# Projecting the indexer queries once for all tiles, with heads packed on partition groups, and 16 bisection steps in place of 18

### What does this kernel compute?

```python
u = _rmsnorm(h, norm1_g[l])
q, c, iq, ik, iw, pv, gates = jnp.split(u @ w_in[l], split_at, axis=-1)
iq = iq.reshape(B, T, IDX_HEADS, IDX_DIM)          # 8 heads of 32
# for each block of 128 queries (qi, qw) against all keys:
rel = jax.nn.relu(jnp.einsum('bqhd,bsd->bqhs', qi, ik))
score = jnp.einsum('bqhs,bqh->bqs', rel, qw)
score = jnp.where(admissible[None], score, -jnp.inf)
_, sel = lax.top_k(score, k_top)                    # k_top = 256
# softmax attention over the selected keys follows
```

### What was edited?

The projection of the index queries leaves the tiles. In the projection stage, 12 groups of 8 matmuls of 512 columns compute it for all tokens; a group holds three heads (the last one two), which land on partitions 0-31, 32-63 and 64-95 of `iqT_all`. The index key weights are loaded three times side by side, so that `ikT` stands on the same three partition groups. In stage A, head h reads group h // 3 at partition 32 * (h % 3). The weights are loaded at the start instead of ahead of the attention. NIT goes from 18 to 16.

```diff
-NIT = 18
+NIT = 16
...
+        iqT_all = carve('R1', BF16, [P, 3, TX])
...
-        wik = carve('R2', BF16, [P, KC, 32])
+        wik = carve('R2', BF16, [P, KC, 96])
+        w_iq2 = carve('R2', BF16, [P, KC, 256])
...
-        pg.dma('pool', wik, win_p[:, :, 896:928], writes=[B('wik')])
+        for r_ in range(3):
+            pg.dma('pool', wik[:, :, 32 * r_:32 * r_ + 32], win_p[:, :, 896:928], writes=[B('wik', r_)])
+        pg.dma('pool', w_iq2, win_p[:, :, 640:896], writes=[B('w_iq2')])
...
-                    last = e.matmul(banks[bk][0:32, 0:n], lhsT=wik[:, kc, :], rhs=uT[:, kc, c0:c1],
+                    last = e.matmul(banks[bk][0:96, 0:n], lhsT=wik[:, kc, :], rhs=uT[:, kc, c0:c1],
...
-            evac_copy(ikT[0:32, c0:c1], banks[bk][0:32, 0:n], [PB[bk]], [B('ikT', bi)])
+            evac_copy(ikT[0:96, c0:c1], banks[bk][0:96, 0:n], [PB[bk]], [B('ikT', bi)])
+        for g in range(3):
+            M = 96 if g < 2 else 64
+            for b in range(4):
+                bk = nxt('gen', allb)
+                c0 = 16 + 512 * b
+
+                def mmi(e, bk=bk, g=g, M=M, c0=c0):
+                    last = None
+                    for kc in range(KC):
+                        last = e.matmul(banks[bk][0:M, 0:512], lhsT=w_iq2[:, kc, 96 * g:96 * g + M],
+                                        rhs=uT[:, kc, c0:c0 + 512], start=(kc == 0), stop=(kc == KC - 1))
+                    return last
+                pg.op('pe', mmi, reads=uT_bufs(c0, c0 + 512) + [B('w_iq2')], writes=[PB[bk]])
+                evac_copy(iqT_all[0:M, g, 512 * b:512 * (b + 1)], banks[bk][0:M, 0:512], [PB[bk]], [B('iqT_all', g, b)])
...
-            pg.dma('pool', w_iq, win_p[:, :, 640:896], writes=[B('w_iq')])
...
-            for half in range(2):
-                bk = nxt('rot4', ROT4)
-
-                def mm(e, bk=bk, half=half, qc=qc):
-                    last = None
-                    for hh in range(4):
-                        h = 4 * half + hh
-                        for kc in range(KC):
-                            last = e.matmul(banks[bk][0:32, hh * 128:(hh + 1) * 128],
-                                            lhsT=w_iq[:, kc, 32 * h:32 * h + 32], rhs=uT[:, kc, qc:qc + 128],
-                                            start=(kc == 0), stop=(kc == KC - 1))
-                    return last
-                pg.op('pe', mm, reads=ub + [B('w_iq')], writes=[PB[bk]])
-                act_copy(iqT_t[0:32, 4 * half:4 * half + 4, :],
-                         banks[bk][0:32, 0:512].rearrange("p (a b) -> p a b", a=4),
-                         [PB[bk]], [B('iqT_t', half)])
...
-                    pg.op('pe', lambda e, bx=bx, h=h, c0=c0, c1=c1, n=n: e.matmul(
-                        banks[bx][:, 0:n], lhsT=iqT_t[0:32, h, :], rhs=ikT[0:32, c0:c1], start=True, stop=True),
-                        reads=[B('iqT_t', h // 4)] + ikb, writes=[PB[bx]])
+                    g_, a_ = h // 3, h % 3
+                    pg.op('pe', lambda e, bx=bx, g_=g_, a_=a_, c0=c0, c1=c1, n=n: e.matmul(
+                        banks[bx][:, 0:n], lhsT=iqT_all[32 * a_:32 * a_ + 32, g_, 128 * j:128 * (j + 1)],
+                        rhs=ikT[32 * a_:32 * a_ + 32, c0:c1], start=True, stop=True),
+                        reads=[B('iqT_all', g_, j // 4)] + ikb, writes=[PB[bx]])
```

More of the change, by code:

```diff
@@ L488, in mm @@
                 for kc in range(KC):
-                    last = e.matmul(banks[bk][0:32, 0:n], lhsT=wik[:, kc, :], rhs=uT[:, kc, c0:c1],
+                    last = e.matmul(banks[bk][0:96, 0:n], lhsT=wik[:, kc, :], rhs=uT[:, kc, c0:c1],
                                     start=(kc == 0), stop=(kc == KC - 1))
                 return last
-            pg.op('pe', mm, reads=uT_bufs(c0, c1) + [B('wik')], writes=[PB[bk]])
-            evac_copy(ikT[0:32, c0:c1], banks[bk][0:32, 0:n], [PB[bk]], [B('ikT', bi)])
+            pg.op('pe', mm, reads=uT_bufs(c0, c1) + [B('wik', 0), B('wik', 1), B('wik', 2)], writes=[PB[bk]])
+            evac_copy(ikT[0:96, c0:c1], banks[bk][0:96, 0:n], [PB[bk]], [B('ikT', bi)])
[12 more added lines that the diff above has]
+                evac_copy(iqT_all[0:M, g, 512 * b:512 * (b + 1)], banks[bk][0:M, 0:512], [PB[bk]], [B('iqT_all', g, b)])
         for m in range(4):
```

### What did one profiled run look like?

How to read it: one execution, slowest core, us unless ns; L and a number is a source line. 1 busy time by engine, 2 the same in 40 slices (tenths; PEclk the granted TensorE clock), 3 DMA queues, 4 the chain that set the end, 5 groups by cost and what they waited for, 6 DMA issues and landing times.

```text
span 3193.2 us, 38482 instructions; the slowest of 8 cores (3179.7 to 3193.2 us)
## 1 busy us (share of the span) xinstructions
PE 2590.0 (81%) x12117; PEld 1043.2 (33%) x12117; DVE 1677.9 (53%) x3041; ACT 853.0 (27%) x1686; POOL 118.7 (4%) x148
## 2 busy tenths in 40 slices
PE   1355687888888776896369999999999999999994
PEld 1224333333333222343223333333333333333331
DVE  2234776767666730332345565565565565465465
ACT  3313455555555553221211101101101100100103
POOL 0050000000000000000000000000000000000000
PEclk9976777668777787998589999999999999999997
DMA  5001000000000003105031121121121121121112
GB/s 110 26 1 24 1 1 1 1 1 1 1 1 1 1 1 53 18 9 126 14 66 33 27 40 34 27 40 34 27 40 34 27 40 34 27 41 33 27 20 106
DMA packets 43379, 91.73 MB, mean 29 GB/s; under 512 B 10496, under 2 KB 18176, under 8 KB 43184
## 3 DMA queue, kind: packets, MB, share of 16 engines
q0 software_dynamic: 34272, 62.23, 12.4%
q1 hardware_dynamic: 8912, 27.04, 2.6%
HBM read 143.09 MB, written 8.39 MB: 47 GB/s over the span
## 4 chain that ended last, share of the span: by engine, by line
PE 74%; DVE 10%; issue 7%; ACT 4%; DMA 4%; POOL 1%; DVEq 0%; ACTq 0%; SPq 0%; POOLq 0%
PE ps L1173 28%; PE ps L1191 11%; PE ps L1193 7%; PE ps L687 4%; PE ps L673 4%; DVE R L774 4%; PE ps L994 3%; PE ps L652 2%; PE ps L852 2%; PE ps L1045 2%; PE ps L836 1%; PE ps L837 1%; PE ps L853 1%; DMA R<-w_in 1%; PE ps L708 1%
## 5 line engine op out<-in xcount | busy, mean ns | idle before, releaser
L1173 PE MATMUL ps<-R 128*128 128x512 bf16 x4096 | 890.9, 379 | 21.5 <-DMA R<-w_eg 21.3
L1196 DVE SCALAR_TENSOR_TENSOR R<-ps,R 128x512 f32<-128x512 f32 x1024 | 676.9, 742 | 0.0
L1173 PEld LDWEIGHTS ps<-R 128*128 128x128 bf16 x4096 | 400.8, 98 | 506.1 <-issue 24.2
L1183 DVE TENSOR_TENSOR R<-R,ps 128x512 bf16<-128x512 f32 x256 | 175.9, 687 | 689.5 <-PE ps L1173 686.2
L1181 ACT ACTIVATE R<-ps 128x512 f32<-128x512 f32 x256 | 152.9, 597 | 1349.5 <-PE ps L1173 1349.5
L1191 PE MATMUL ps<-R 128*128 128x512 bf16 x1024 | 385.5, 376 | 57.8 <-DVE R L1196 0.4
L774 DVE TENSOR_SCALAR_CACHE_REDUCE R<-R 128x144 bf16<-128x144 f32 (+15 forms) x288 | 392.0, 1361 | 34.2 <-DVE R L782 2.2
L1193 PE MATMUL ps<-R 128*128 128x512 bf16 x1024 | 386.3, 377 | 0.0
L840 ACT ACTIVATE R<-ps,R 128x512 bf16<-128x512 f32 x304 | 208.0, 686 | 189.6 <-PE ps L837 187.2
L1191 PEld LDWEIGHTS ps<-R 128*128 128x128 bf16 x1024 | 98.1, 96 | 487.2 <-issue 472.1
L677 ACT ACTIVATE R<-ps 128x512 bf16<-128x512 f32 (+4 forms) x448 | 170.7, 432 | 78.2 <-PE ps L673 76.7
(11 more groups left out here) (165 smaller groups left out, 1786.3 us busy)
## 6 DMA issues: line engine op xcount, KB each, us to landing
R<-x SPq DMA_DIRECT2D x32, 512.0 KB, 3.5
R<-w_eg POOLq DMA_DIRECT2D x32, 512.0 KB, 5.2
R<-w_eu POOLq DMA_DIRECT2D x32, 512.0 KB, 6.8
R<-w_ed POOLq DMA_DIRECT2D x32, 512.0 KB, 5.3
out<-R SPq DMA_DIRECT2D x16, 512.0 KB, 2.6
R<-w_in POOLq DMA_DIRECT2D x6, 1024.0 KB, 17.9
R<-w_out POOLq DMA_DIRECT2D x1, 2048.0 KB, 22.2
R<-norm_g SPq DMA_DIRECT2D x2, 512.0 KB, 8.3
```

The costliest lines, as they stand in the source:

```text
L1173: last = e.matmul(banks[bk][:, 0:512], lhsT=wt[:, kc, fh * 128:(fh + 1) * 128], rhs=uT[:, kc, c0:c0 + 512], start=(kc == 0), stop=(kc == K ...
L1183: pg.op('dve', lambda e, bU=bU, si=si, s=s, fh=fh, b=b: e.tensor_tensor(out=hid[s][:, fh, 512 * b:512 * (b + 1)], in0=silt[si], in1=banks[ ...
L1196: pg.op('dve', lambda e, bk=bk, j=j, hh=hh, e_=e_: e.scalar_tensor_tensor(out=hacc[:, j, 512 * hh:512 * (hh + 1)], in0=banks[bk][:, 0:512] ...
```

### How fast was the old version?

| | before |
|---|---|
| median of 3 runs | 3193.96 us (3190.03 to 3283.63) |
| profiled execution | 3194.7 us, span of the slowest core 3193.2 us |
| spans of the 8 cores | 3179.7 to 3193.2 us |
| TensorE matmul busy | 2590.0 us (81%) |
| VectorE busy | 1677.9 us (53%) |
| ScalarE busy | 853.0 us (27%) |
| projection stage, matmuls of L489 and L502 | 159 to 197 us of the span |
| attention stage | about 258 to 1233 us of the span |

### What did the forecast say?

TensorE was taken to run without gaps in the projection stage and set the pace behind the attention head; 21 - 38 - 45 - 20 - 4 = -86 us gave about 3110 us, 3070 to 3160 us in 8 of 10.

### What happened to the run time?

Faster: a run takes 2.2% less time than it did.

| | before | after |
|---|---|---|
| median | 3194.93 us (10 runs) | 3125.19 us (10 runs) |
| ratio of after to before | | 0.978 [0.977, 0.9791] |
| spans of the cores in the profiled execution | 3179.7 to 3193.2 us | 3105.0 to 3120.8 us |

The change makes the kernel 2.2% faster, about 70 us; 3110 us were forecast, in a range of 3070 to 3160 us. In some executions, of either kernel, the cores of one die show a lower granted clock and the time is up to some per cent longer; the ratio leaves out the longest of these.

What follows compares the result with a forecast made beforehand.

Steps and rivals of the forecast that it cites:

- the overlap: Attention stage: a head pair's two products, on different partition groups, run together, 0.4 us a round; without it about 3153 us.
- the shorter bisection: VectorE in attention: two steps fewer give -20 us where TensorE waits: first two bisections, last one, a few tile starts.
- The head: Start of each of 16 attention tiles: removing the query projection gives back about 2.4 us, not 4.9; -38 us.
- The scoring: Attention stage behind the head: 0.4 us saved per 1.93 us round, over 112 pairs of 512 columns; -45 us.
- The added work: Projection stage: 96 new matmuls at 0.22 us each, paid in full on a gapless TensorE; +21 us.
- One load less ahead of the attention: Before the first attention tile: one load fewer; -4 us.

### Why the forecast came out right, and which term was mis-sized

The time fell by 70 us, from 3194.93 to 3125.19 us. The forecast was -86 us. Undone one at a time, the overlap cost 46 us, the projection taken from the head 27 us and the shorter bisection 19 to 24 us. By the terms of the forecast, with times of core 0:

- **Main cause.** The two products of a pair of index heads, which the change puts on different partition groups, now run at the same time. The pair takes 0.61 us instead of 1.03, and a round of scoring (the two products of a pair and two weighted sums) 1.51 instead of 1.93 us at half clock (granted clock 0.50). With the heads only reordered, so that three of four pairs shared a partition group again, the kernel took 3171.67 us, 46 us more, and the scoring of 13 tiles 261.3 instead of 224.6 us; another 10.5 us of that run lie outside the scoring, with more time at half clock, and are not isolated. The forecast took this overlap for likely without a row to show it; it holds. The Trainium skill (TensorEngine Tiling (Array Packing), Key Properties) says that different tiles of the array can execute in parallel; the traces agree: 0.00 us between the two starts on different groups, 0.40 us on the same one.

- **The head: right.** The forecast let only 2.4 of the 4.92 us of projection count, since ScalarE's 2.44 us of diagonals lie beneath it: 38 us in 16 tiles. Thirteen heads fell from 88.5 to 51.8 us, 2.8 us each. What is left is mostly a wait for the diagonals: built one stage earlier, they let the heads fall to 23.1 us.

- **The scoring: mis-sized, 32.2 us instead of 45.** The step that failed is the one that took one tile's round of 1.93 us, a round at half clock, for all 112 rounds of 512 columns. Of the 99 rounds on core 0 that are followed by another of 512 columns, 31 ran above half clock before the change. Thirteen of these were the short first round of a tile; the other 18 took 1.33 us on average, less than the 1.51 us that the overlap gives at half clock. After the change no round ran above half clock. So all 112 rounds, taken together on core 0, fell from 193.3 to 166.1 us: 27.2 us, where the forecast had 45. The other 5 us of the 32.2 are rounds of fewer columns, which the forecast left out; that the term missed by 13 us and not by 18 is luck. The 64 dense projection matmuls at the head had kept the clock up for the first rounds: put back as unread extra work, they brought 34 rounds over half clock again and shortened the scoring by 9.2 us, though they cost 29.4 us at the heads. The net of that run, 3152.47 us, says that the projection was still worth moving.

- **The shorter bisection: right, about 20 us.** With 18 steps again the kernel took 3148.97 us, and core 0 took 19.0 us more: 4.4 us in the first tiles, 10.4 us in the first four turns of the loop (one tile each), where the wait of TensorE for VectorE at the end of scoring grew from 1.2 to 4.7 and to 3.7 us in two tiles, and 5.9 us in the last bisection, which has no scoring beside it. The eight turns between grew by nothing in sum, so there two steps are hidden. The forecast named these places (the first bisections, the last one, a few starts of a tile), but no row priced its 20 us, and that the size came out so near is partly luck.

- **The added work: right.** The 96 moved matmuls take 21.1 us without idle time (forecast 21). The first sum of scoring comes 11.0 us later on core 0, 16.0 us later on core 3, and 11.3 us later on the average of the eight cores, where the forecast had 17. One load less ahead of the attention takes most of the difference back: with that load and the matmuls of the heads put back, the first sum came 10.6 us later again on the average of the cores, of which one head is about 2. The forecast gave that load 4 us without a row for it.

The total of 70 us misses the forecast by 16 us, for the most part by the 13 us of the scoring. The spans of the cores of one execution differ by 13 to 16 us, so the last few us of the slowest core are not worth explaining.

### What carries over to other kernels?

Products with a short contraction of 32 rows should sit on different partition groups and be issued in pairs on different groups; the order of issue alone decided about 46 us here. When dense work is moved off the head of a stage, look at what lay under it (here 2.44 us of ScalarE) and at the clock behind it, for both come to light only when it is gone. A round that is read from one tile should be read in several, at both clocks, before it is multiplied by a hundred.

### What did the runs show of the hardware?

The overlap is decided pair by pair: within one tile, pairs on one partition group took 1.03 us and the next pair, on two groups, 0.61 us, at the same granted clock of 0.50.

TensorE can be busy all the time and stay at half clock, 1.2 GHz. In the run with the projection put back, the stretch from 742 to 752 us of core 0 shows TensorE busy 10.00 of 10.00 us at a granted clock of 0.50; it alternated between products of 32 rows and sums of 128 rows, and the granted clock had been 1.00 during the dense projection ahead (734.00 to 737.75 us). In the changed kernel the clock was 0.50 in all 99 rounds of core 0. Removing the 2.24 us wait ahead of them left it there; with dense work put ahead of them, 34 rounds ran above it. What it is about the scoring that keeps the clock low is left open: no run changed the size of its products or sums.
